# Order of the first loads and of ScalarE's first weight half in a decoder layer

## The chip, the cores and the metric

The kernel runs on the eight cores of one Trainium2 chip, each with its own copy of the program. Nothing is exchanged between cores. The metric is the device time of the slowest core in microseconds. Engines are named as in the profile: PE (TensorE matmul), PEld (its weight loads), DVE (VectorE), ACT (ScalarE), POOL (GpSimd) and SP (SyncE, which issues all loads here).

## What is computed

One decoder layer: a SwiGLU half step, two causal sparse-attention mixers with a gated merge, and a second SwiGLU half step, each modulated by a condition vector c. Only the beginning matters here:

```
c_act = jax.nn.silu(c)
mod = c_act @ w_ada[l] + b_ada[l]
sh1, sc1, g1, sh2, sc2, g2, sh3, sc3, g3 = jnp.split(mod, N_MOD, axis=-1)
f1 = swiglu(modulate(x, sh1, sc1), ffn1_w_in[l], ffn1_w_out[l])
x = layer_norm(ALPHA * x + 0.5 * g1[:, None, :] * f1, ln1_g[l], ln1_b[l])
```

with modulate(x, shift, scale) = x * (1 + scale) + shift. All arrays are float32; SEQ is 512, D_MODEL 1024, D_FF 2816.

## The kernel before

Every core computes the first half step for all 512 tokens and the later parts for its own 64. Feature columns lie on the 128 partitions, in DC = 8 chunks. The weights come from HBM as one stream of units, 128 x 1024 floats (512 KB) each, into a ring of buffers (raw).

For the first half step a product in float32 is made of three products of rounded halves: hi x hi, hi x lo and lo x hi. So each unit of weights is split: ACT copies raw into w_hi (rounded, L901 in copy, called by hi_until), DVE subtracts to get w_lo (L1205). The modulated input is treated alike: ACT makes tmp = xa * scale + shift (L937), then u_hi (L901), and DVE makes u_lo (L1254).

The first stage runs over k = 0 to 7, one chunk of input features at a time, with one unit of weights, "first" k, for eight output banks. For each k:
- DVE, in modulation(k), makes two blocks of the modulation (ada_block, L1228: a 128 x 1024 product with c_act with a running sum), adds the bias (L1263) and makes aff, the scale (L1264). That is mod_ready.
- ACT, in inputs(0, 0), waits for chunk k of x and for mod_ready, makes tmp and u_hi of the chunk, and then w_hi of unit k (hi_until(k)).
- DVE makes u_lo, then w_lo, and then goes to modulation(k + 1).
- PE waits for w_hi and u_hi, makes eight hi x hi products (L574), then waits for w_lo and u_lo and makes the sixteen others (L578, L579).

hi_until(u) makes every w_hi up to unit u that isn't made yet, in order, and waits for the unit's load and for a free one of the three w_hi buffers. All engines work through their instructions in the order of the program.

SP issues the loads in program order, all on one queue. At the start: two rows of c, then for each k the two blocks of w_ada (load_ada, 512 KB each, into a ring of four buffers ada; from the fifth on SP first waits for ada_done, the DVE block that frees the buffer), chunk k of x (256 KB, into xa) and unit k of the stream (load_unit, 512 KB). With k = 0 goes vec, the table of biases (60.5 KB). The eight groups hold some 14.7 MB. Then the stream goes on, with the further blocks of w_ada between its units.

Later, between about 394 and 408 us, the first half step is normalised and a second u is made (inputs(1, 2), used at L618), and from some 510 us on PE works through the rest of the stream (L547), which isn't split.

Of the kernel before, what the change touches and what calls it, by code (L numbers as in the profile page):

```python
# [166 lines left out]
def decoder_layer(nc, x_t, c_row, w_ada_t, vecs, consts, rope_tab, small_w, stream, out):  # L167
    ctx = ExitStack()
    with ctx:
# [3 lines left out]
        def sem(name):  # L173
            return ctx.enter_context(nc.semaphore(name))
# [33 lines left out]
        def at(name, kb, shape, dt=F32):  # L208
            return nc.alloc_sbuf_tensor_at(name, shape, dt, offset=int(arena + kb * 1024))
# [12 lines left out]
        xa = at("xa", 140, [P, DC, S])  # L222
# [65 lines left out]
        x_loaded, raw_loaded = loaded, [sem(f"raw_loaded{i}") for i in range(early)] + loaded  # L288
# [46 lines left out]
        def wait_lo(engine, u):  # L335

            engine.wait_ge(lo_ready_pool if u in POOL_LO else lo_ready, LO_COUNT[u])

        def wait_raw(engine, u):
            engine.wait_ge(raw_loaded[SLOT[u]], 16 * (NTH[u] + (SLOT[u] >= early)))  # L340

        def parts(u):
            s = PART_SLOT[SPLIT[u]]
            return w_hi[s], w_lo[s]
# [19 lines left out]
        def b_slot(b):  # L364
            return b % ADA_RING
# [6 lines left out]
        @block.sync  # L372
        def _(sp):
            def load_unit(u):
                v = BEFORE[u]
                if u == MORE_RAW["hidden"][0]:

                    sp.wait_ge(units_done, U[("kv", "small")])
                    sp.dma_start(cs_tab[:, :, :], rope_tab).then_inc(rope_loaded, 16)
                if u == MORE_RAW["xa"][0]:  # L380

                    sp.wait_ge(t_ready, DC)
                    sp.wait_ge(ub_ready, 2 * DC)
                    sp.wait_ge(res_ready, 1)
                if u == MORE_RAW["inputs"][0]:

                    sp.wait_ge(units_done, U[("kv", "vw")] + 1)
                    sp.wait_ge(us_ready, 1)
                if u == MORE_RAW["sources"][0]:

                    for s, n in ((logits_done, NI), (kv_up_done, 2), (v_turned, 2), (key_roped, 4), (q_roped, 3)):
                        sp.wait_ge(s, n)
                if u == MORE_RAW["tmp"][0]:

                    for s, n in ((s_done, N_ITEMS), (pv_done, len(PAIRS)), (y_ready, 2), (t_done, N_ITEMS)):
                        sp.wait_ge(s, n)
                if u == MORE_RAW["merged"][0]:

                    sp.wait_ge(m_gated, 1)
                    sp.wait_ge(units_done, U[("br", 0, 1, 1)] + 1)  # L400
                if v is not None:

                    if v in SPLIT:
                        wait_lo(sp, v)
                    else:
                        sp.wait_ge(units_done, v + 1)
                sp.dma_start(raw[SLOT[u]][:, :], stream[u]).then_inc(raw_loaded[SLOT[u]], 16)

            def load_ada(b):
                if b >= ADA_RING:  # L410
                    sp.wait_ge(ada_done, b - ADA_RING + 1)
                sp.dma_start(ada[b_slot(b)][:, :], w_ada_t[ADA_ORDER[b]]).then_inc(ada_loaded[b_slot(b)], 16)

            sp.dma_start(tmp[7][:1, :], c_row[:, :S]).then_inc(c_loaded, 16)
            sp.dma_start(tmp[6][:1, :], c_row[:, S:]).then_inc(c_loaded, 16)
            for k in range(DC):
                load_ada(2 * k)
                load_ada(2 * k + 1)
                if k == 0:
                    sp.dma_start(vec[:, :], vecs).then_inc(vec_loaded, 16)  # L420
                sp.dma_start(xa[:, k, :], x_t[:, k, :]).then_inc(x_loaded[k], 16)
                load_unit(k)
            b = 2 * DC
            for u in range(DC, UNITS):

                while u >= DC + ADA_LAG and b < NADA and b - 2 * DC <= max(2, ADA_PACE * (u - DC - RAW + 1)):
                    load_ada(b)
                    b += 1
                if u == DC + ADA_LAG + 2:
                    sp.dma_start(con[:, :], consts).then_inc(con_loaded, 16)  # L430
                    sp.dma_start(smw[:, :], small_w).then_inc(con_loaded, 16)
                load_unit(u)
            for n in range(2):
                sp.wait_ge(final_ready, n + 1)
                sp.dma_start(out[:, n * W // 2:(n + 1) * W // 2], zsq[:, n * W // 2:(n + 1) * W // 2]).then_inc(stored, 16)
            sp.wait_ge(stored, 32)
# [70 lines left out]
        def _(pe):  # L507
# [361 lines left out]
            for s, (_, w) in enumerate(STRIPS2):  # L869
                if s == 1:  # L870
                    pe.wait_ge(rows_ready, 2)
                    norm_row(3)
                if s >= 2:
                    pe.wait_ge(h_read, s - 1)
                for i in range(DC * w // UW):
                    if s == 0:
                        pe.wait_ge((u3_front, u3_back)[i % 2], i // 2 + 1)
                    own_pair(U[("hid2", s, i, 0)], U[("hid2", s, i, 1)], H_BANK[s % 2], us3, i, DC, w)
                    if s and i == 0:
                        turn_hidden(s - 1)  # L880
# [9 lines left out]
        def _(act):  # L890
# [9 lines left out]
            def copy(to, of, scale=1.0):  # L900
                return nc.scalar.activation(to, of, ACT.Copy, scale=scale)  # L901
# [3 lines left out]
            def hi_until(u_last):  # L905

                while next_hi[0] < len(SPLIT_UNIT) and SPLIT_UNIT[next_hi[0]] <= u_last:
                    s = next_hi[0]
                    u = SPLIT_UNIT[s]
                    wait_raw(act, u)  # L910
                    v = PART_BEFORE[s]
                    if v is not None:
                        act.wait_ge(units_done, SPLIT_UNIT[v] + 1)
                    copy(parts(u)[0][:, :], raw[SLOT[u]][:, :]).then_inc(hi_ready, 1)
                    next_hi[0] += 1
# [5 lines left out]
            def inputs(p, at):  # L921

                def hi(k):
                    act.wait_ge(ub_ready, p * DC + k + 1)
                    copy(u_hi[:, k, :], tmp_u[k % 4][:, :]).then_inc(uh_ready, 1)

                for k in range(DC):
                    if p == 0:
                        act.wait_ge(x_loaded[k], 16)
                        act.wait_ge(mod_ready, k + 1)  # L930
                    else:
                        act.wait_ge(t_ready, k + 1)
                    if k >= 4:

                        act.wait_ge(u_ready, p * DC + k - 3)
                    scale, shift = (aff[:, 0, k:k + 1], mod[:, k:k + 1]) if p == 0 else (aff[:, 0, k:k + 1], aff[:, 1, k:k + 1])
                    nc.scalar.activation(tmp_u[k % 4][:, :], xa[:, k, :], ACT.Identity, scale=scale, bias=shift).then_inc(ub_ready, 1)  # L937
                    if p == 0:
                        hi(k)
                        hi_until(k)  # L940
                    elif k:
                        hi(k - 1)
                if p:
                    hi(DC - 1)

            for n in range(2):
                act.wait_ge(c_spread, n + 1)
                nc.scalar.activation(c_act[:, n * S:(n + 1) * S], bank[n][:, :], ACT.Silu).then_inc(c_ready, 1)  # L948
            inputs(0, 0)


# [46 lines left out]
            nc.scalar.activation(tmp[3][:, :], tmp[3][:, :], ACT.Sqrt).then_inc(std_ready, 1)  # L998
            ahead(U[("out", 2, DC - 1)])
            inputs(1, 2)  # L1000

            def swap(to, of, rows, scale=1.0):
# [168 lines left out]
            for s, (_, w) in enumerate(STRIPS2):  # L1171
                if s:
                    gated(s - 1)
                if s == 1:
                    row_copy(3)
                act.wait_ge(units_done, U[("hid2", s, DC * w // UW - 1, 1)] + 1)
                if s >= 2:
                    act.wait_ge(h_turned, s - 1)
                copy(strip[s % 2][:, :w], H_BANK[s % 2][:, :w]).then_inc(h_read, 1)
# [5 lines left out]
        def _(dve):  # L1185
# [349 lines left out]
            for s, (_, w) in enumerate(STRIPS2):  # L1535
                n = w // P
                dve.wait_ge(sg_ready, s + 1)
                tt(hs[:, HC * s:HC * s + n, :], turned_part(bank[4 + s % 2], n, 1), sg[s % 2][:, :n, :], ALU.mult).then_inc(h2_ready, 1)
# [143 lines left out]
```

## Time and profile before

| | |
|---|---|
| median of 3 runs | 611.51 us (611.27 to 612.19) |
| profiled execution | 611.5 us, its slowest core (core 4) with a span of 609.5 us |
| spans of the eight cores | 606.5 to 609.5 us |
| PE busy | 570.4 us (94%) |
| DVE busy | 334.8 us (55%) |
| ACT busy | 206.9 us (34%) |
| loaded | 142.63 MB, mean 234 GB/s |

A span is the time from the first to the last instruction of a core. In a timeline a row begins with its start and its duration in us, and the bracket at its end gives the engine's idle time before it and what ended it. A DMA has two times: its issue by SP, and its landing, which is the issue plus the "us to landing". Two numbers of one engine's successive rows may overlap by about 0.1 us. L547 and the like are lines of the kernel before.

### The profile page before, as it was taken

How to read it: one execution, taken by the hardware profiler on the slowest of the kernel's cores; microseconds unless marked ns; L12 is line 12 of the kernel's file. 1: busy time of each engine (PE TensorE's matmuls, PEld its weight loads, DVE VectorE, ACT ScalarE, POOL GpSimd, SP SyncE). 2: the span in 40 equal slices, each digit the busy share in tenths (PEclk: the TensorE clock that was granted, in tenths of full speed). 3: DMA queues.
4: the chain of work that ended last, by engine and by line, in shares of the span. 5: the costliest groups of instructions: out<-in, count | busy, mean ns of one | idle time of the engine just before them, and what ended most of it. 6: DMA issues, size and time to landing. Idle time of an engine off the chain costs nothing.

```text
span 609.5 us, 7048 instructions; the slowest of 8 cores (606.5 to 609.5 us)
## 1 busy us (share of the span) xinstructions
PE 570.4 (94%) x2731; PEld 401.5 (66%) x2731; DVE 334.8 (55%) x530; ACT 206.9 (34%) x319; POOL 35.7 (6%) x42
## 2 busy tenths in 40 slices
PE   4988999999999999999999999589999999899994
PEld 2866788888888888888888878367555546433421
DVE  3666545755566565566557468785659783210002
ACT  3334553122232332212322233466344474331200
POOL 0000000000000000000000000324560000000000
PEclk9999999999999999999999999879999999999999
DMA  8999953856675776676679233509688999999991
GB/s 251 276 288 335 331 197 116 268 183 227 213 215 195 241 239 207 184 233 201 213 220 299 93 110 114 166 3 305 203 277 279 324 334 322 328 330 324 324 326 69
DMA packets 40069, 142.63 MB, mean 234 GB/s; under 512 B 4578, under 2 KB 4834, under 8 KB 40036
## 3 DMA queue, kind: packets, MB, share of 16 engines
q1 hardware_dynamic: 40036, 142.18, 73.1%
q8 instruction: 22, 0.36, 0.2%
q14 instruction: 11, 0.09, 0.1%
HBM read 141.90 MB, written 0.26 MB: 233 GB/s over the span
## 4 chain that ended last, share of the span: by engine, by line
PE 79%; DMA 8%; DVE 7%; ACT 3%; issue 2%; SPq 0%; DVEq 0%; ACTq 0%
PE bank L524 19%; PE bank L525 18%; PE bank L526 18%; PE bank L547 14%; DMA raw<-stream 5%; DMA xa<-x_t 2%; DVE ada L1228 1%; ACT w_hi L901 1%; PE bank L691 1%; DMA ada<-w_ada_t 1%; PE bank L782 1%; PE bank L762 1%; PE bank L819 1%; PE bank L558 1%; PE bank L741 1%
## 5 line engine op out<-in xcount | busy, mean ns | idle before, releaser
L1205 DVE TENSOR_TENSOR w_lo<-raw,w_hi 128x1024 fp32r<-128x1024 f32 x71 | 86.8, 1225 | 122.9 <-ACT w_hi L901 122.8
L901 ACT ACTIVATE w_hi<-raw 128x1024 fp32r<-128x1024 f32 x75 | 79.1, 1057 | 188.0 <-PE bank L526 173.5
L524 PE MATMUL bank<-u_hi,w_hi 128*128 128x512 f32 x336 | 131.6, 392 | 0.7 <-ACT tmp L957 0.7
L525 PE MATMUL bank<-u_lo,w_hi 128*128 128x512 f32 x336 | 131.0, 390 | 0.0
L526 PE MATMUL bank<-u_hi,w_lo 128*128 128x512 f32 x336 | 130.9, 390 | 0.0
L1228 DVE SCALAR_TENSOR_TENSOR ada<-ada,c_act 128x1024 f32<-128x1024 f32 x72 | 86.4, 1219 | 8.2 <-ACT c_act L948 7.1
L524 PEld LDWEIGHTS bank<-u_hi,w_hi 128*128 128x128 f32 x336 | 63.1, 188 | 17.6 <-issue 3.6
L526 PEld LDWEIGHTS bank<-u_hi,w_lo 128*128 128x128 f32 x336 | 63.1, 188 | 13.3
L525 PEld LDWEIGHTS bank<-u_lo,w_hi 128*128 128x128 f32 x336 | 63.1, 188 | 12.9
L524 PE MATMUL bank<-h_hi,w_hi 128*128 128x512 f32 x176 | 69.2, 393 | 1.2 <-DVE h_lo L1285 1.1
L525 PE MATMUL bank<-h_lo,w_hi 128*128 128x512 f32 x176 | 68.7, 390 | 0.0
L526 PE MATMUL bank<-h_hi,w_lo 128*128 128x512 f32 x176 | 68.6, 390 | 0.0
L524 PEld LDWEIGHTS bank<-h_hi,w_hi 128*128 128x128 f32 x176 | 33.0, 188 | 10.0 <-DVE h_lo L1285 2.4
L526 PEld LDWEIGHTS bank<-h_hi,w_lo 128*128 128x128 f32 x176 | 33.1, 188 | 7.0
L525 PEld LDWEIGHTS bank<-h_lo,w_hi 128*128 128x128 f32 x176 | 33.0, 188 | 6.7
L547 PE MATMUL bank<-raw,us 128*64 128x512 f32 (+1 forms) x124 | 33.1, 584 | 0.0
L574 PE MATMUL bank<-u_hi,w_hi 128*128 128x512 f32 x64 | 18.4, 435 | 12.1 <-ACT w_hi L901 12.1
L901 ACT ACTIVATE h_hi<-tmp 128x512 fp32r<-128x512 f32 x22 | 13.9, 633 | 37.5 <-DVE tmp L1281 37.5
L578 PE MATMUL bank<-u_lo,w_hi 128*128 128x512 f32 x64 | 25.1, 392 | 0.0
L579 PE MATMUL bank<-u_hi,w_lo 128*128 128x512 f32 x64 | 24.9, 390 | 0.0
L574 PEld LDWEIGHTS bank<-u_hi,w_hi 128*128 128x128 f32 x64 | 12.5, 205 | 18.7 <-ACT w_hi L901 16.2
L455 POOL TENSOR_TENSOR xa<-xa,tmp 128x512 f32<-128x512 f32 x4 | 5.2, 1317 | 314.8 <-ACT tmp L901 314.8
(266 smaller groups left out, 623.3 us busy)
## 6 DMA issues: line engine op xcount, KB each, us to landing
raw<-stream SPq DMA_DIRECT2D x127, 512.0 KB, 8.9
ada<-w_ada_t SPq DMA_DIRECT2D x72, 512.0 KB, 6.0
raw_inputs<-stream SPq DMA_DIRECT2D x20, 512.0 KB, 18.4
raw_xa<-stream SPq DMA_DIRECT2D x16, 512.0 KB, 14.6
raw_hidden<-stream SPq DMA_DIRECT2D x12, 512.0 KB, 14.0
raw_sources<-stream SPq DMA_DIRECT2D x8, 512.0 KB, 18.5
raw_tmp<-stream SPq DMA_DIRECT2D x8, 512.0 KB, 17.8
xa<-x_t SPq DMA_DIRECT2D x8, 256.0 KB, 12.2
```

The lines of the kernel that those rows point to most:

```text
L524: mm(psum[:, :], hi[:, w], x_hi[:, k, :], start=k == 0, stop=False)
L525: mm(psum[:, :], hi[:, w], x_lo[:, k, :], start=False, stop=False)
L526: last = mm(psum[:, :], lo[:, w], x_hi[:, k, :], start=False, stop=k == count - 1)
L547: last = mm(psum[rows_of(half), :w], x[:, k, :], raw[SLOT[u]][:, j * w:(j + 1) * w], start=k == 0, stop=k == chunks - 1)
L558: last = nc.tensor.transpose(to[:, c * P:(c + 1) * P], src[:, c * P:(c + 1) * P], ident)
L574: mm(bank[j][:, :], hi[:, cols[j]], u_hi[:, k, :], start=k == 0, stop=False)
L578: mm(bank[j][:, :], hi[:, cols[j]], u_lo[:, k, :], start=False, stop=False)
L579: last = mm(bank[j][:, :], lo[:, cols[j]], u_hi[:, k, :], start=False, stop=k == DC - 1)
L691: last = mm(bank[3][rows_of(t), :CHID], cmp_in[t][:, l, :, :].rearrange("p g i -> p (g i)"), raw[SLOT[U[("w1", t, i)]]][:, j * CHID:(j + 1 ...
L901: return nc.scalar.activation(to, of, ACT.Copy, scale=scale)
L1205: tt(lo[:, :], raw[SLOT[u]][:, :], hi[:, :].bitcast(F32), ALU.subtract).then_inc(lo_ready, 1)
L1228: nc.vector.scalar_tensor_tensor(out=w, in0=w, scalar=1.0, in1=c_act[:, :], op0=ALU.mult, op1=ALU.mult, accum_out=mod[:, a:a + 1]).then_in ...
```

## The change

Two edits. SP issues chunk k of x ahead of the two blocks of w_ada of the same k instead of behind them (and behind vec at k = 0); the unit of the stream stays last in its group. ACT makes w_hi of unit 0 before it waits for x and the modulation of chunk 0; the later call hi_until(0) in the loop then finds nothing left to make. For k = 1 to 7 ACT's order is as it was. No instruction is added or dropped.

```diff
--- before.py
+++ after.py
@@ -414,11 +414,11 @@
             sp.dma_start(tmp[7][:1, :], c_row[:, :S]).then_inc(c_loaded, 16)
             sp.dma_start(tmp[6][:1, :], c_row[:, S:]).then_inc(c_loaded, 16)
             for k in range(DC):
+                sp.dma_start(xa[:, k, :], x_t[:, k, :]).then_inc(x_loaded[k], 16)
                 load_ada(2 * k)
                 load_ada(2 * k + 1)
                 if k == 0:
                     sp.dma_start(vec[:, :], vecs).then_inc(vec_loaded, 16)
-                sp.dma_start(xa[:, k, :], x_t[:, k, :]).then_inc(x_loaded[k], 16)
                 load_unit(k)
             b = 2 * DC
             for u in range(DC, UNITS):
@@ -925,6 +925,8 @@
                     copy(u_hi[:, k, :], tmp_u[k % 4][:, :]).then_inc(uh_ready, 1)
 
                 for k in range(DC):
+                    if p == 0 and k == 0:
+                        hi_until(0)
                     if p == 0:
                         act.wait_ge(x_loaded[k], 16)
                         act.wait_ge(mod_ready, k + 1)
```

## Rows read from the trace of the kernel before

**Rows 1.** Spans of the cores, with the mean granted clock.

```profile
core 0: 608.4 us, clock 0.989
core 1: 608.2 us, clock 0.988
...
core 3: 607.8 us, clock 0.990
core 4: 609.5 us, clock 0.990
...
core 7: 608.2 us, clock 0.989
```

**Rows 2.** Core 4 by stretches (us, busy us and instructions).

```profile
core 4: us, PE busy (x) PEld busy (x) DVE busy (x) ACT busy (x) POOL busy (x), PEclk, DMA share, GB/s
...
13.00:66.00 53.00, 47.24 (x192) 36.69 (x192) 35.10 (x59) 18.89 (x23) 0.00 (x0) 1.00 0.99 306
396.00:411.00 15.00, 12.10 (x44) 9.03 (x45) 13.41 (x19) 9.54 (x15) 3.54 (x3) 0.79 0.01 2
480.00:560.00 80.00, 76.86 (x570) 36.16 (x571) 28.61 (x78) 34.83 (x79) 0.00 (x0) 1.00 1.00 329
```

**Rows 3.** PE's longest wait, core 4, 66 to 400 us (total, times, longest).

```profile
PE bank L618 <- DVE u_lo L1254: 10.0, 1, 10.0
```

**Rows 4.** Timeline of core 4 (start us, us, what, idle before): DVE, ACT, PE.

```profile
11.90 0.69 DVE L1254 TENSOR_TENSOR u_lo<-tmp,u_hi 128x512 fp32r<-128x512 f32 x1 [1.61 <-ACT u_hi L901]
12.85 1.23 DVE L1205 TENSOR_TENSOR w_lo<-raw,w_hi 128x1024 fp32r<-128x1024 f32 x1 [0.25 <-ACT w_hi L901]
13.99 1.22 DVE L1228 SCALAR_TENSOR_TENSOR ada<-ada,c_act 128x1024 f32<-128x1024 f32 x1
...
15.13 1.22 DVE L1228 SCALAR_TENSOR_TENSOR ada<-ada,c_act 128x1024 f32<-128x1024 f32 x1
...
10.39 0.81 ACT L937 ACTIVATE tmp<-xa,mod,aff 128x512 f32<-128x512 f32 x1 [3.33 <-DVE aff L1264]
...
11.77 1.04 ACT L901 ACTIVATE w_hi<-raw 128x1024 fp32r<-128x1024 f32 x1
...
12.87 3.78 PE L574 MATMUL bank<-u_hi,w_hi 128*128 128x512 f32 x8 [6.44 <-ACT w_hi L901]
...
20.22 1.98 PE L574 MATMUL bank<-u_hi,w_hi 128*128 128x512 f32 x8
...
25.78 1.69 PEld L574 LDWEIGHTS bank<-u_hi,w_hi 128*128 128x128 f32 x8 [0.39 <-ACT w_hi L901]
```

**Rows 5.** DMA issues at 3.38 us, core 4, and 3.52, core 1 (last: us to landing).

```profile
raw<-stream SPq DMA_DIRECT2D x1, 512.0 KB, 8.2
...
raw<-stream SPq DMA_DIRECT2D x1, 512.0 KB, 7.4
```

**Rows 6.** Timeline of core 0: DVE, then ACT; the DMA issue at 38.23.

```profile
13.09 0.69 DVE L1254 TENSOR_TENSOR u_lo<-tmp,u_hi 128x512 fp32r<-128x512 f32 x1 [3.17 <-ACT u_hi L901]
14.87 1.23 DVE L1205 TENSOR_TENSOR w_lo<-raw,w_hi 128x1024 fp32r<-128x1024 f32 x1 [1.09 <-ACT w_hi L901]
16.01 1.22 DVE L1228 SCALAR_TENSOR_TENSOR ada<-ada,c_act 128x1024 f32<-128x1024 f32 x1
...
11.58 0.81 ACT L937 ACTIVATE tmp<-xa,mod,aff 128x512 f32<-128x512 f32 x1 [4.49 <-DMA xa<-x_t]
...
13.78 1.06 ACT L901 ACTIVATE w_hi<-raw 128x1024 fp32r<-128x1024 f32 x1 [0.73 <-DMA raw<-stream]
18.93 0.82 ACT L937 ACTIVATE tmp<-xa,mod,aff 128x512 f32<-128x512 f32 x1 [4.09 <-DVE aff L1264]
...
57.64 0.81 ACT L937 ACTIVATE tmp<-xa,mod,aff 128x512 f32<-128x512 f32 x1 [4.02 <-issue]
...
xa<-x_t SPq DMA_DIRECT2D x1, 256.0 KB, 8.4
```

**Rows 7.** Core 4: ACT timeline at k = 1 and 7; DMA issues at 29.68, 36.40.

```profile
16.84 0.81 ACT L937 ACTIVATE tmp<-xa,mod,aff 128x512 f32<-128x512 f32 x1 [4.03 <-DVE aff L1264]
...
57.71 0.82 ACT L937 ACTIVATE tmp<-xa,mod,aff 128x512 f32<-128x512 f32 x1 [4.01 <-issue]
...
xa<-x_t SPq DMA_DIRECT2D x1, 256.0 KB, 13.5
...
xa<-x_t SPq DMA_DIRECT2D x1, 256.0 KB, 13.8
```

**Rows 8.** Core 1: the DMA issue at 30.06, and ACT timeline.

```profile
xa<-x_t SPq DMA_DIRECT2D x1, 256.0 KB, 14.3
...
44.43 0.82 ACT L937 ACTIVATE tmp<-xa,mod,aff 128x512 f32<-128x512 f32 x1 [4.53 <-DMA xa<-x_t]
...
57.99 0.82 ACT L937 ACTIVATE tmp<-xa,mod,aff 128x512 f32<-128x512 f32 x1 [4.02 <-issue]
```

## The prediction

> **What bounds the kernel now.** I read the spans of all cores first [rows 1]: they lie within 3 us of each other, and core 4 is the slowest, with 609.5 us in an execution that took 611.5 us. So 2.0 us lie around the span, and that execution is at the median of the runs shown (611.51). Next the table by stretches [rows 2]: from 13 to 66 us, the stage that the change touches, TensorE is busy 47.2 of 53 us while the DMA engines are busy 0.99 of it, at 306 GB/s. From 396 to 411 us they are nearly idle (2 GB/s): every buffer is full and the loads wait for TensorE. From 480 to 560 us they are full again (1.00, 329 GB/s). Between 66 and 400 us TensorE waits for one thing of any size, 10.0 us before the second normalisation's u [rows 3], an event that follows from its own earlier work. So a shift of the first stage's end goes through to the end of the kernel one for one: the queue of loads is empty at about 400 us and starts again from TensorE.
>
> The first stage itself is read from the timeline of core 4 [rows 4]. For one chunk k a loop goes from engine to engine: DVE makes two modulation blocks (1.14 us from start to start) and aff, ACT makes tmp and u_hi, DVE makes u_lo and w_lo and only then starts the blocks of the next k. From tmp's start to u_lo's start 1.51 us pass, then on core 4 another 0.95 until w_lo (it waits for w_hi), then 1.14 until the next block. On core 0, where nothing lands late after k = 0, tmp starts at 18.93 for k = 1 and at 57.64 for k = 7 [rows 6]: six periods of 6.45 us. There is no slack in this loop, so what delays u_lo(0) delays tmp(7), w_hi(7) and TensorE's last eight products of the stage. TensorE isn't in it: its k = 0 takes from 12.87 to 20.22 us on core 4, and k = 1 is done 0.39 us before 25.78, where it waits for w_hi(2): 5.2 us, less than a period [rows 4].
>
> **The ACT half of the change: w_hi(0) ahead of input chunk 0.** It is ready to run when raw(0) has landed. That load is issued at 3.38 us on core 4 and lands 8.2 us later, at 11.58 [rows 5]; tmp started at 10.39 and w_hi had 11.77, so before the change w_hi followed u_hi and the landing was just hidden. ACT works in order: tmp(0), u_hi(0) and thus u_lo(0) now wait behind raw(0). The amount of data ahead of raw(0) in the queue is the same in both orders, so I take its landing as unchanged.
> - Core 4: w_hi 11.6 to 12.68 (1.04 to 1.06 long [rows 4, 6]), u_lo at 12.68 + 1.51 = 14.19 in place of 11.90. What comes back: w_lo no longer waits for w_hi and follows u_lo after some 0.61 in place of 0.95. Next block at 14.19 + 0.61 + 1.14 = 15.94 in place of 13.99: **+1.95**.
> - Core 0: raw(0) is what w_hi waited for, until 13.78 [rows 6]. w_hi ends at 14.84, u_lo at 16.35 in place of 13.09, next block at 18.10 in place of 16.01: **+2.1**. Here x(0) was late too (tmp waited for it until 11.58), and w_lo lost 1.09 us to w_hi; both are in the difference.
> - Read in the same way, cores 3, 5 and 6 look like core 0 (+2.1 each), cores 1, 2 and 7 like core 4 (+1.4, +1.7, +1.7).
> - TensorE's first eight products need u_hi and w_hi: they start with u_hi's end, about 14.2, in place of 12.87 on core 4. It is not worth anything: k = 0 then ends at 21.6 and k = 1 at 26.8, before w_hi(2) (25.8 in the rows, 27.7 then). If raw(0) had landed before the modulation was ready, TensorE would start 1.0 us earlier instead, and the loop would gain only the 0.34 us of w_lo.
>
> **The SP half: x(k) ahead of ada(2k) and ada(2k+1).** No bytes are added. In each group the last of the two blocks now lands where x(k) landed, and the 256 KB in front of them are x. After the block's landing a whole block (1.71 us from its start to tmp's start: 15.13 and 16.84 [rows 4, 7]) lies in front of tmp, where x needed none. For k = 0: on core 4 ada(1) lands some 0.7 to 1.2 us later, tmp could start at about 11.3, still hidden behind w_hi(0), 12.68. If that cover were gone it would cost 0.9 us. The issue of x(k) is no longer behind SP's wait for a free ada buffer (ada_done); behind that wait stand ada and raw as before, in the same order, and nobody waits for SP, as loads land 7 to 15 us after their issue. POOL's queue isn't touched. vec lands behind the two blocks in both orders, and DVE's bias addition, which needs it, comes after both.
>
> For k > 0 it decides whether a late start is absorbed. On core 4 tmp(1) to tmp(7) took 57.71 - 16.84 = 40.87 us [rows 7], 2.15 more than six periods: that is starvation, at x(4), raw(4), x(5), raw(5) and ada of k = 6. A later start meets less of it, but the moved landings count 1.71 us earlier:
> - Core 4: tmp(5) would be at 16.84 + 1.95 + 4 x 6.45 = 44.59, its second block at 42.88; x(5) was issued at 29.68 and landed after 13.5, at 43.18 [rows 7]: +0.30. For k = 6: block at 49.63, x(6) landed at 36.40 + 13.8 = 50.20: +0.57. tmp(7) at 58.36 in place of 57.71: **+0.65**.
> - Core 1: block of k = 5 at 42.3, x(5) landed at 30.06 + 14.3 = 44.36 [rows 8], so tmp(5) 46.07 and tmp(7) 58.97 in place of 57.99: **+1.0** (its tmp(1) stood at 16.85 and is taken at +1.4). Cores 2 and 7 give +0.7 and +1.7 in this way.
> - Core 0: block of k = 6 at 51.5, x(6) landed at 38.23 + 8.4 = 46.6 [rows 6]. No starvation, all of **+2.1** stays. So with 3, 5 and 6.
>
> **The sum.** Core 0: 608.4 + 2.1 = 610.5; core 4: 609.5 + 0.65 = 610.2; core 3: 609.9; core 7: 609.9; core 1: 609.2. The slowest is at 610.5, with 2.0 around it 612.5. The mean of the eight shifts is 1.55 us. Which core has the longest rest changes from one execution to the next, and then the median moves by the mean shift: 611.5 + 1.55 = 613.05. I take the middle, **612.8**, with 612.2 to 613.4 for this case alone.
>
> **A page's rule beside it.** [rows 7] show loads landing 13.5 and 13.8 us after issue, and [rows 6] ACT idle for raw. The Trainium skill, page "DMA: Bandwidth & Descriptors", section "Rules for kernel authors", says to issue a DMA early and to wait for its semaphore late; the ACT half does the opposite with raw(0), which speaks against the change, and the rows agree. The same page's "Specifications" puts a core's share of HBM at about 358 GB/s; a group of 1.84 MB would by that figure take 5.1 us (an estimate from the page), under the period, so nothing would be absorbed, which is rival A. The row's 306 GB/s makes it 6.0 us.
>
> **Rivals.**
> - A, nothing is absorbed. Landings are tied to when the buffers come free, so with a later loop they come later too, and starvation stays as it is. For it: SP does wait for ada_done. Against: loads queue for 7 to 15 us, which hides that wait. Core 4 then has 609.5 + 1.95 = 611.45, the execution **613.5**.
> - B, the start costs less. x(0) was the slow load on core 0 (tmp waited for it until 11.58), and in front of the queue it may overlap with the start of the others, so that raw(0) lands about 1 us earlier on cores 0, 3, 5 and 6; these have +1.1, core 4 keeps +0.65. Slowest core 4 at 610.2 and core 0 at 609.5; by core 4 612.2, by the mean of the shifts (1.05) 612.6, and some less where core 4 isn't slowest: **612.1**, within 0.2%.
> - C, faster. raw(0) lands before the modulation is ready (it decides from about 10.3 us on, 1.3 us earlier than on core 4 and 3.4 than on core 0), w_hi(0) is hidden, and x in front takes away the stalls: core 0 loses 1.58 (x) + 0.73 (raw) + 0.34, core 4 up to 2.15 + 0.34. The slowest is then near 607.4: **609.4**. Against it: the earliest landing of raw(0) on any core is core 1's, issued at 3.52 and landed after 7.4, at 10.9 [rows 5], and the DMA engines are full in this stage.
> - That the change doesn't do what it says is possible for x alone: on cores 1, 2, 4 and 7 x(0) was never waited for, so its move brings nothing there. That is in the forecast.
>
> **How the numbers follow.** Forecast 0.52, A 0.20, B 0.21, C 0.07. What a measurement of this kernel can tell is about 0.2%, here 1.2 us: faster is under 610.3, slower over 612.7. The forecast's own range lies on both sides of that bound: 0.32 of its 0.52 over it, 0.20 under. Slower 0.32 + 0.20 = 0.52; same 0.20 + 0.21 = 0.41; faster 0.07. The range 611.5 to 614.0 leaves out C and the ends of A and B, about 0.2.
>
> **What the profile after would show.** Right: on ACT the first w_hi starts between 11 and 14 us, waiting for raw, and tmp(0) right behind it without a wait; u_lo(0) about 2 to 3 us later than before; w_lo(0) without idle time; no waits of ACT for xa after k = 0, and a few of DVE for ada at k = 4 to 6 in their place on the starved cores; tmp(7) at 58 to 60 us. Wrong if raw(0) lands before 10.3 us, if tmp(7) starts where it did, or if it starts later and the span doesn't follow.

## The result and the profile after

The changed kernel takes **613.28 us** (median of 16 executions), the kernel before 611.67 in the same comparison: a ratio of 1.0027, 95% interval 1.0019 to 1.0034, or +1.6 us. The profiled execution of the changed kernel took 612.7 us, with 610.7 us for its slowest core, again 2.0 us around the span. In many executions of the later experiments some cores had a mean granted clock near 0.965 or 0.957 in place of 0.99, which made the time some 6 or 10 us longer, so a time given there "at 0.99", "at 0.965" or "at 0.957" is the median over the executions in which the lowest of the cores' clocks was near that value, for both kernels on one chip. The spans of some cores, beside [rows 1]:

```profile
core 0: 608.9 us, clock 0.988
core 1: 610.5 us, clock 0.988
...
core 4: 610.7 us, clock 0.986
...
core 7: 608.7 us, clock 0.990
```

The mean of the eight went from 607.7 to 609.7 us. Core 4 by stretches, in the columns of [rows 2]:

```profile
13.00:66.00 53.00, 46.76 (x188) 36.70 (x189) 35.86 (x60) 20.62 (x26) 0.00 (x0) 1.00 0.98 308
396.00:411.00 15.00, 11.13 (x36) 8.53 (x37) 14.53 (x21) 10.34 (x16) 2.43 (x3) 0.66 0.03 4
480.00:560.00 80.00, 76.69 (x574) 36.78 (x573) 30.06 (x81) 35.85 (x81) 0.00 (x0) 1.00 1.00 329
```

TensorE has four products fewer between 13 and 66 us (188 in place of 192), as the stage now ends behind 66 us; the loads are as full as before (0.98, 308 GB/s), they still come to rest at 400 us, and the tail from 480 us on is the same to 0.2 us. So the loss is made in the first stage and carried through. Its start on core 4, where [rows 4] show the same instructions of before (the line numbers behind the added lines are two higher):

```profile
12.58 1.06 ACT L901 ACTIVATE w_hi<-raw 128x1024 fp32r<-128x1024 f32 x1 [5.66 <-DMA raw<-stream]
13.54 0.80 ACT L939 ACTIVATE tmp<-xa,mod,aff 128x512 f32<-128x512 f32 x1
...
15.03 0.69 DVE L1256 TENSOR_TENSOR u_lo<-tmp,u_hi 128x512 fp32r<-128x512 f32 x1 [3.45 <-ACT u_hi L901]
15.64 1.22 DVE L1207 TENSOR_TENSOR w_lo<-raw,w_hi 128x1024 fp32r<-128x1024 f32 x1
16.77 1.22 DVE L1230 SCALAR_TENSOR_TENSOR ada<-ada,c_act 128x1024 f32<-128x1024 f32 x1
...
15.14 3.75 PE L574 MATMUL bank<-u_hi,w_hi 128*128 128x512 f32 x8 [8.86 <-ACT u_hi L901]
```

w_hi(0) now comes first, when raw(0) has landed at 12.54, and tmp(0) follows it at a distance of 0.96 us with no other wait. u_lo(0) starts at 15.03 in place of 11.90, w_lo(0) directly behind it, and the first block of k = 1 at 16.77 in place of 13.99. TensorE's first products start with u_hi(0), as the bracket says, at 15.14 in place of 12.87.

Core 0, beside [rows 6]:

```profile
11.24 1.06 ACT L901 ACTIVATE w_hi<-raw 128x1024 fp32r<-128x1024 f32 x1 [4.26 <-DMA raw<-stream]
12.21 0.80 ACT L939 ACTIVATE tmp<-xa,mod,aff 128x512 f32<-128x512 f32 x1
...
13.70 0.69 DVE L1256 TENSOR_TENSOR u_lo<-tmp,u_hi 128x512 fp32r<-128x512 f32 x1 [3.08 <-ACT u_hi L901]
14.31 1.22 DVE L1207 TENSOR_TENSOR w_lo<-raw,w_hi 128x1024 fp32r<-128x1024 f32 x1
16.22 1.23 DVE L1230 SCALAR_TENSOR_TENSOR ada<-ada,c_act 128x1024 f32<-128x1024 f32 x1 [0.70 <-DMA ada<-w_ada_t]
...
18.10 1.23 DVE L1230 SCALAR_TENSOR_TENSOR ada<-ada,c_act 128x1024 f32<-128x1024 f32 x1 [0.65 <-DMA ada<-w_ada_t]
```

Here raw(0) landed at 11.2, 2.5 us earlier than in the trace of before, and still the first block of k = 1 starts 0.2 us later (16.22 for 16.01). In place of a wait for w_hi there are two idle times of 0.70 and 0.65 us, both ended by the landing of a block. That DVE waits for the blocks of k = 1 is new.

The end of the stage on core 4, beside [rows 7] (tmp(1), tmp(7), and ACT's first silu, which starts when TensorE has finished the stage):

```profile
19.63 0.81 ACT L939 ACTIVATE tmp<-xa,mod,aff 128x512 f32<-128x512 f32 x1 [4.63 <-DVE aff L1266]
...
58.89 0.81 ACT L939 ACTIVATE tmp<-xa,mod,aff 128x512 f32<-128x512 f32 x1 [4.02 <-issue]
...
67.20 0.60 ACT L959 ACTIVATE tmp<-bank 128x512 f32<-128x512 f32 x1 [3.98 <-PE bank L579]
```

From tmp(1) to tmp(7) 39.26 us pass, 0.56 over six periods of 6.45, where it was 2.15 before.

### The profile page after: what moved, and what is told of

The parts are those of the page before. It is cut to its first block, busy times and chain, and to the rows that moved or that the text cites. A ratio compares the mean times of both kernels' runs of the same rounds, so it can differ in the third digit from the quotient of the medians.

```text
span 610.7 us, 7047 instructions; the slowest of 8 cores (608.7 to 610.7 us)
## 1 busy us (share of the span) xinstructions
PE 571.4 (94%) x2730; PEld 402.8 (66%) x2731; DVE 334.4 (55%) x530; ACT 206.7 (34%) x319; POOL 35.2 (6%) x42
## 4 chain that ended last, share of the span: by engine, by line
PE 80%; DVE 4%; DMA 3%; ACT 2%; issue 2%; DVEq 0%; another core or an unknown queue 0%; ACTq 0%
PE bank L524 19%; PE bank L526 18%; PE bank L525 18%; PE bank L547 14%; DMA raw<-stream 3%; PE bank L691 1%; PE bank L782 1%; PE bank L762 1%; PE bank L618 1%; PE bank L819 1%; PE bank L619 1%; PE bank L620 1%; PE bank L558 1%; ACT w_hi L901 1%; DVE tmp L1349 1%
## 5 line engine op out<-in xcount | busy, mean ns | idle before, releaser
L524 PEld LDWEIGHTS bank<-u_hi,w_hi 128*128 128x128 f32 x336 | 63.1, 188 | 17.6 <-issue 3.6
L526 PEld LDWEIGHTS bank<-u_hi,w_lo 128*128 128x128 f32 x336 | 63.1, 188 | 13.2
L525 PEld LDWEIGHTS bank<-u_lo,w_hi 128*128 128x128 f32 x336 | 63.1, 188 | 12.9
## 6 DMA issues: line engine op xcount, KB each, us to landing
raw_hidden<-stream SPq DMA_DIRECT2D x12, 512.0 KB, 14.2
```

The costliest lines, as they stand in the source:

```text
L524: mm(psum[:, :], hi[:, w], x_hi[:, k, :], start=k == 0, stop=False)
L525: mm(psum[:, :], hi[:, w], x_lo[:, k, :], start=False, stop=False)
L526: last = mm(psum[:, :], lo[:, w], x_hi[:, k, :], start=False, stop=k == count - 1)
```

## Experiments

The time is the maximum of eight cores, and which core is the slowest changes from one execution to the next. The stage's end is told apart better, so each kernel is read in its trace by five numbers, each the **mean over the eight cores**: the starts of u_lo(0), of the first block of k = 1 and of tmp(7), DVE's idle time for ada from k = 1 on, and the end of the stage, which is the start of ACT's first silu. Differences are taken from the mean of the two traces of the kernel before (stage end 65.31), unless said otherwise. Five of the nine kernels have two traces, which differ by 0.1 to 0.7 us in the last column, and four have one. So a difference of less than about 0.7 us in that column says nothing.

| Kernel | u_lo(0) | block of k = 1 | idle for ada | tmp(7) | stage end |
|---|---|---|---|---|---|
| before | 12.55 | 14.92 | 0.27 | 57.29 | 65.62 |
| before, second trace | 12.23 | 14.85 | 0.00 | 56.68 | 65.00 |
| changed | 14.55 | 16.54 | 0.95 | 59.00 | 67.33 |
| changed, second trace | 14.29 | 16.17 | 0.52 | 58.29 | 66.61 |
| SP half alone | 12.69 | 15.51 | 1.83 | 58.49 | 66.82 |
| SP half alone, second trace | 12.76 | 15.86 | 1.55 | 58.19 | 66.51 |
| ACT half alone | 14.69 | 16.43 | 0.00 | 57.99 | 66.31 |
| ACT half alone, second trace | 14.58 | 16.32 | 0.00 | 57.87 | 66.19 |
| x(0) alone ahead | 12.76 | 14.85 | 0.00 | 57.05 | 65.38 |
| x(1) to x(7) ahead | 12.50 | 14.92 | 1.15 | 57.95 | 66.27 |
| ACT half, raw(0) loaded first | 14.21 | 15.95 | 0.00 | 57.51 | 66.04 |
| before, late by two products | 12.39 | 17.13 | 0.00 | 58.68 | 67.00 |
| block ahead | 12.35 | 14.62 | 4.93 | 54.67 | 63.13 |
| block ahead, second trace | 12.21 | 14.99 | 3.62 | 54.03 | 62.65 |

The stage itself hardly feels the lower mean clock: from tmp(7) to the stage's end 8.3 us pass on the mean in the traces of before and also in the first one of the SP half alone, where every core had 0.957 to 0.968. In experiment 3 two cores were at a granted clock of 0.81 in this stretch and took 9.2 us.

**1. The SP half alone**

```diff
             for k in range(DC):
+                sp.dma_start(xa[:, k, :], x_t[:, k, :]).then_inc(x_loaded[k], 16)
                 load_ada(2 * k)
...
-                sp.dma_start(xa[:, k, :], x_t[:, k, :]).then_inc(x_loaded[k], 16)
                 load_unit(k)
```

> The SP half alone: x(k) is issued ahead of the two blocks of w_ada, ACT's order is as before. My theory (the cost is mostly w_hi(0) in front of tmp(0) behind raw(0)): tmp(0) some 0.2 us later than before on the mean of the cores, w_hi(0) just behind u_hi(0), DVE idle for ada at k = 1 on about half the cores (0.5 to 1.5 us), tmp(7) later by 0.5 to 1.0 us, mean of the spans +0.5 to +1.0, time 612.0 to 612.7. Rival (the loads make the cost): all of the change's +1.6 us, 613.3. Rival (x ahead relieves the waits for x): mean of the spans below that of before, time under 611.4.

Measured: stage end 66.82, +1.5 us. The ratio of the times, 1.0003 (0.9969 to 1.0038), mixes executions at several clocks; at 0.957 the time is 620.8 us in place of 619.2, +1.6. That is more than my theory allowed, and near the rival. DVE on core 2, which is done with w_lo(0) half a microsecond later than in the trace of before:

```profile
12.68 0.69 DVE L1254 TENSOR_TENSOR u_lo<-tmp,u_hi 128x512 fp32r<-128x512 f32 x1 [1.61 <-ACT u_hi L901]
13.62 1.23 DVE L1205 TENSOR_TENSOR w_lo<-raw,w_hi 128x1024 fp32r<-128x1024 f32 x1 [0.26 <-ACT w_hi L901]
17.26 1.22 DVE L1228 SCALAR_TENSOR_TENSOR ada<-ada,c_act 128x1024 f32<-128x1024 f32 x1 [2.41 <-DMA ada<-w_ada_t]
...
18.58 1.22 DVE L1228 SCALAR_TENSOR_TENSOR ada<-ada,c_act 128x1024 f32<-128x1024 f32 x1
```

DVE is idle for 2.41 us until the first block of k = 1 has landed. Such idle times are on every core, 1.1 to 2.7 us in sum; 57% of them are at k = 1, on four cores, the rest at k = 2 to 4.

> The SP half alone again, for the same reason. Theory: DVE idle for ada by 1 to 2 us a core, most of it at k = 1, stage end +1.0 to +1.5 us, time +0.15 to +0.25%. Rival (the first run was a chance of its chip): no idle time for ada beyond 0.3 us, stage end within 0.4 us of before.

Measured: idle 1.55 us, stage end 66.51, +1.2; at 0.965 615.9 us in place of 614.6 (the overall ratio, 1.0101 with 1.0045 to 1.0158, mixes the clocks). As the theory had it: four fifths of the idle time are at k = 1, the rest at k = 2 to 4.

**2. The ACT half alone**

```diff
                 for k in range(DC):
+                    if p == 0 and k == 0:
+                        hi_until(0)
                     if p == 0:
```

> The ACT half alone: w_hi(0) ahead of tmp(0), loads in the order of before. My theory: raw(0) lands where it did (11 to 14 us by core), tmp(0) starts 1.1 us behind it, u_lo(0) some 2.4 us later than before on the mean of the cores, the first block of k = 1 1.8 us later, of which up to 0.5 is absorbed by less starvation: mean of the spans +1.3 to +1.8, time 612.8 to 613.4. Rival (the loads make the cost): within 0.5 us of before, 611.2 to 612.1.

Measured: stage end 66.31, +1.0, less than the 1.3 to 1.8 of the expectation. The first block of k = 1 is 1.5 us late, so half a microsecond is absorbed by k = 7. The ratio 1.0000 (0.9946 to 1.0054) is inconclusive; at 0.957 the time is 620.1 us (two executions) in place of 619.2.

> The ACT half alone again, since the chip of its first run disturbed two to all of the cores. Theory: tmp(0) starts 0.96 us behind w_hi(0) on every core, no DVE idle time for ada, stage end +0.7 to +1.3 us, time +0.1 to +0.25%. Rival (the SP half is all of the change): within 0.3 us of before.

Measured: stage end 66.19, +0.9; at 0.99 610.0 us in place of 608.7, while the ratio over all is 0.9992 (0.9952 to 1.0031). ACT on core 1, one of the four where raw(0) landed late:

```profile
14.18 1.06 ACT L901 ACTIVATE w_hi<-raw 128x1024 fp32r<-128x1024 f32 x1 [7.15 <-DMA raw<-stream]
15.14 0.80 ACT L939 ACTIVATE tmp<-xa,mod,aff 128x512 f32<-128x512 f32 x1
...
21.23 0.81 ACT L939 ACTIVATE tmp<-xa,mod,aff 128x512 f32<-128x512 f32 x1 [4.63 <-DVE aff L1266]
...
59.93 0.82 ACT L939 ACTIVATE tmp<-xa,mod,aff 128x512 f32<-128x512 f32 x1 [4.02 <-issue]
```

tmp(0) is 0.96 us behind w_hi(0), and from tmp(1) to tmp(7) there are exactly six periods (38.70 us): once late, nothing starves it. So the stage's end follows raw(0): 64.3 to 64.8 us on the four cores where raw(0) landed by 10.7 us (0, 2, 5 and 6), 67.6 to 68.3 where it landed after 13.5. Most of this is still there in the spans of the same trace:

```profile
core 0: 603.5 us, clock 0.989
core 1: 607.0 us, clock 0.988
core 2: 603.4 us, clock 0.987
core 3: 605.5 us, clock 0.988
```

The four late cores end at 606.4 us on the mean, the four others at 603.6: 2.8 us, where the ends of their stages are 3.3 us apart.

**3. The ACT half with raw(0) loaded first**

```diff
+            load_unit(0)
             for k in range(DC):
                 load_ada(2 * k)
...
-                load_unit(k)
+                if k:
+                    load_unit(k)
```

> The ACT half, with raw(0) as the first load behind the rows of c and the other loads in the order of before: w_hi(0) is hidden, and what was a wait for raw(0) becomes a wait for ada and x(0), which land 512 KB later. My theory (what costs is raw(0)'s landing plus 1.06 us of w_hi, not ACT's order as such): w_hi(0) ends before 8 us, x(0) lands at 11 to 14 us, tmp(0) starts there, 1.1 us earlier than with the ACT half alone; mean of the spans +0.3 to +0.9, time 611.9 to 612.5. Rival (ACT's order costs wherever raw(0) is): as the ACT half alone. Rival (hiding w_hi wins): time under 611.2.

Measured: u_lo(0) at 14.21, stage end 66.04, +0.7, between the ACT half and before; 0.2 of it come from the two cores with the clock of 0.81, so that little is left to tell it from before. tmp(0) starts 0.4 to 0.5 us earlier than with the ACT half alone, not 1.1. ACT on core 0:

```profile
7.05 1.05 ACT L903 ACTIVATE w_hi<-raw 128x1024 fp32r<-128x1024 f32 x1
13.48 0.81 ACT L941 ACTIVATE tmp<-xa,mod,aff 128x512 f32<-128x512 f32 x1 [5.38 <-DMA xa<-x_t]
```

w_hi(0) is made at 7 us, in time that ACT had to spare. tmp(0) waits for x(0) instead on four cores, and on the others for aff, whose blocks also land later. The cover that the change lacks can be had, but the 512 KB that buy it push x(0) back to where raw(0) was (12.3 us on the mean, raw(0) 12.2 and 12.1 with the ACT half alone). The ratio, 0.9998 (0.9935 to 1.0061), tells nothing; at 0.957 the time is 619.3 us (three executions) in place of 619.2.

**4. A late start and nothing else**

```diff
                 lo_until(k)
+                if k == 0:
+                    for n in range(2):
+                        tt(h_lo[:, 2 * n:2 * n + 2, :].rearrange("p a b -> p (a b)"), c_act[:, :], c_act[:, :], ALU.mult)
```

> The kernel before with two additional DVE products of 128x1024 into unused memory between w_lo(0) and the blocks of k = 1: the loop is late by 2 x 1.14 = 2.3 us from k = 1 on, and TensorE's k = 0 and everything before is as it was. My theory (the start of the stage goes through to the end, less what starvation absorbs): tmp(1) +2.3 us, tmp(7) +1.6 to +2.3, mean of the spans the same as tmp(7), time 613.1 to 613.8. Rival (the tail or the loads absorb a late start): below +0.8 us, under 612.4.

DVE on core 2:

```profile
15.25 1.22 DVE L1205 TENSOR_TENSOR w_lo<-raw,w_hi 128x1024 fp32r<-128x1024 f32 x1 [1.50 <-ACT w_hi L901]
16.39 2.35 DVE L1273 TENSOR_TENSOR h_lo<-c_act 128x1024 fp32r<-128x1024 f32 x2
18.67 1.22 DVE L1228 SCALAR_TENSOR_TENSOR ada<-ada,c_act 128x1024 f32<-128x1024 f32 x1
```

The two products take 2.28 us. Measured: first block of k = 1 +2.25 us, tmp(7) +1.7, stage end +1.7. After the stage's end the six cores at a clock of 0.99 need 539.9 us, the six of the second trace of before on another chip 539.8, and at 0.957 the time is 621.5 us in place of 619.2, +2.3. So what is late at the end of the stage is late at the end of the kernel; the absorption, 0.6 us, is all in the stage.

**5. The kernel before again, for its trace**

> The kernel before, unchanged, for a trace beside those of the experiments. Both theories: the mean over the cores of the first stage's end (ACT's first silu) near 65.6 us, as in its first trace; if it differs by more than 0.7 us, differences between single traces of that size say nothing.

Measured: stage end 65.00, 0.6 us under the first trace. It isn't the same cores that start late: in the first trace u_lo(0) is after 12.7 us on cores 0, 3, 5 and 6, here on 0, 3, 4 and 6. Both times it is one core of each pair of neighbours (last section).

**6. x(0) alone, and all but x(0)**

```diff
             for k in range(DC):
+                if k == 0:
+                    sp.dma_start(xa[:, k, :], x_t[:, k, :]).then_inc(x_loaded[k], 16)
                 load_ada(2 * k)
...
-                sp.dma_start(xa[:, k, :], x_t[:, k, :]).then_inc(x_loaded[k], 16)
+                if k:
+                    sp.dma_start(xa[:, k, :], x_t[:, k, :]).then_inc(x_loaded[k], 16)
```

> Only x(0) is issued ahead of its blocks; x(1) to x(7) and ACT as before. Theory revised after the loads alone (stage end +1.2 us, DVE idle for ada 1.8 us): the cost comes where a block lands last in its group and DVE is already waiting, which is k = 1 above all. Then x(0) alone costs little, as x(0) and its blocks sit before raw(0) in either order: stage end within 0.5 us of before. Rival (it is x(0) in front of ada(0) and ada(1)): +0.8 us or more.

Measured: no idle time for ada, stage end 65.38, +0.1 over the mean of the two traces and +0.4 over the one of the same chip: nothing that this can tell from zero. The ratio is 1.0032 (0.9989 to 1.0076), and the times contradict each other: +1.5 us at 0.99 (four executions), -0.4 at 0.965. At k = 1 core 0 shows the wait that the order of before has when the loads are slow, one for x:

```profile
11.23 0.81 ACT L940 ACTIVATE tmp<-xa,mod,aff 128x512 f32<-128x512 f32 x1 [4.32 <-DVE aff L1267]
...
18.77 0.81 ACT L940 ACTIVATE tmp<-xa,mod,aff 128x512 f32<-128x512 f32 x1 [5.12 <-DMA xa<-x_t]
```

The other kernel has the two conditions turned round (`if k:` ahead, `if k == 0:` behind).

> x(1) to x(7) are issued ahead of their blocks, x(0) and ACT as before. Revised theory: this holds most of the cost of the SP half: DVE idle for ada by 1 to 2 us a core, stage end +0.7 to +1.2 us. Rival: no idle time of DVE for ada, stage end within 0.3 us of before.

Measured: stage end 66.27, +1.0 over the mean, +1.3 over the trace of the same chip, and a ratio of 1.0043 (0.9996 to 1.0090), which mixes the clocks: at 0.965 the time is 615.6 us in place of 615.9. The idle times are on four of the cores only, at k = 2 to 5, the greatest on core 5:

```profile
20.93 1.23 DVE L1231 SCALAR_TENSOR_TENSOR ada<-ada,c_act 128x1024 f32<-128x1024 f32 x1 [0.84 <-DMA ada<-w_ada_t]
...
28.66 1.23 DVE L1231 SCALAR_TENSOR_TENSOR ada<-ada,c_act 128x1024 f32<-128x1024 f32 x1 [1.09 <-DMA ada<-w_ada_t]
...
37.20 1.23 DVE L1231 SCALAR_TENSOR_TENSOR ada<-ada,c_act 128x1024 f32<-128x1024 f32 x1 [1.89 <-DMA ada<-w_ada_t]
```

So by the end of the stage most of the cost of the SP half comes from x(1) to x(7), and x(0) alone has none that can be told; the times do not confirm it. And the place is another than the revised theory had: no core waits for the blocks of k = 1 here, while with the whole half 57 and 79% of the idle time are there. The waits at k = 1 appear only when x(0) and the later chunks are both ahead; the last section shows which landing they follow.

**7. The changed kernel again**

> The changed kernel itself, on one chip with both of its halves. Theory: both halves cost, and not by their sum, as the late start of the ACT half leaves the blocks more time to land: mean stage end +1.5 to +2.2 us over the kernel before, time about +0.25%.

Measured: stage end 66.61, +1.3, a little less than expected (the two traces together +1.7); at 0.965 616.4 us in place of 614.6. None of its executions was at 0.99, so the overall ratio of 1.0115 (1.0056 to 1.0173) is no measure of the change. The halves alone gave +1.4 and +0.9, 2.3 together, and both at once 1.7. The sum isn't reached: with the late start of the ACT half DVE asks later for the blocks of k = 1, and the idle time for ada is 0.5 to 0.9 us in place of 1.5 to 1.8.

**8. One block of the next chunk made in DVE's idle time**

If the loop through DVE and ACT sets the stage, shortening it must pay. DVE idles 1.6 us in every k while ACT makes tmp and u_hi. From the kernel before:

```diff
             def modulation(k):

-                for n in range(2):
+                for n in range(1 if k >= 4 else 2):
                     ada_block()
...
             for k in range(DC):
+                if 3 <= k < DC - 1:
+                    ada_block()
                 input_lo(0, k)
```

> An attempt at a faster kernel, from before: for k = 3 to 6 DVE makes the first modulation block of k + 1 in the 1.6 us in which it waits for u_hi(k). If the loop through DVE and ACT sets the stage, its period falls from 6.45 to some 5.3 us where the block has landed, and then the loads set it: tmp(7) 1 to 3 us earlier, stage end -1 to -3 us, time 608.5 to 610.5. Rival (the loads set the stage already, DVE only waits earlier): within 0.5 us of before.

Measured: stage end 63.13, -2.2 us; the ratio 1.0016 (0.9971 to 1.0061) over all clocks says nothing, at 0.99 the time is 607.6 us in place of 609.0, at 0.965 613.7 in place of 615.9.

> The attempt at a faster kernel again: the block of k + 1 made while DVE waits for u_hi(k), k = 3 to 6. If the gain of the first run's stage end (0.9 us on the mean, 1.5 to 2 us on the better cores) is real, time -0.15 to -0.4% against before. Rival (chance): within 0.1%.

Measured: stage end 62.65, -2.7 us (the expectation's 0.9 us for the first run is a misreading; it was 2.2); 607.49 us (12 executions), ratio **0.9956**, 0.9914 to 0.9998. The whole interval is below 1, but the two kernels have different shares of executions at each clock. At 0.99 the time is 606.6 us in place of 608.7, at 0.965 612.5 in place of 614.6: some 2 us less at either. DVE on core 1, around u_lo of k = 4:

```profile
36.36 0.15 DVE L1264 TENSOR_SCALAR aff<-mod 128x1 f32<-128x1 f32 x1
36.43 1.22 DVE L1228 SCALAR_TENSOR_TENSOR ada<-ada,c_act 128x1024 f32<-128x1024 f32 x1
...
38.11 0.69 DVE L1254 TENSOR_TENSOR u_lo<-tmp,u_hi 128x512 fp32r<-128x512 f32 x1 [0.45 <-ACT u_hi L901]
39.06 1.23 DVE L1205 TENSOR_TENSOR w_lo<-raw,w_hi 128x1024 fp32r<-128x1024 f32 x1 [0.26 <-ACT w_hi L901]
40.20 1.22 DVE L1228 SCALAR_TENSOR_TENSOR ada<-ada,c_act 128x1024 f32<-128x1024 f32 x1
```

The block of k = 5 (36.43) stands in the gap, u_lo(4) still follows u_hi with 0.45 us of idle time, and only one block stands between w_lo(4) and the next aff. The period is 5.3 us. Where the loads are slow, DVE now waits for them; core 0 of the same trace:

```profile
30.89 1.23 DVE L1228 SCALAR_TENSOR_TENSOR ada<-ada,c_act 128x1024 f32<-128x1024 f32 x1 [1.54 <-DMA ada<-w_ada_t]
...
38.25 1.23 DVE L1228 SCALAR_TENSOR_TENSOR ada<-ada,c_act 128x1024 f32<-128x1024 f32 x1 [2.86 <-DMA ada<-w_ada_t]
...
45.01 1.23 DVE L1228 SCALAR_TENSOR_TENSOR ada<-ada,c_act 128x1024 f32<-128x1024 f32 x1 [2.25 <-DMA ada<-w_ada_t]
...
50.27 1.23 DVE L1228 SCALAR_TENSOR_TENSOR ada<-ada,c_act 128x1024 f32<-128x1024 f32 x1 [0.75 <-DMA ada<-w_ada_t]
```

Its four idle times are 7.4 us in sum, and still its stage ends at 63.4 us. The spans of that trace are 599.8 to 604.3 us.

## Why the prediction was right, and where it wasn't

The forecast was 612.8 us, slower by 1.3; measured are 613.28 and +1.6, in the range and on the side that had the larger chance. The path (a later start of the stage that goes through to the end) was right. Where a good part of the cost arises was not, and that the number came out so near is in part luck.

- **The place and the size of the sum.** It gave a mean shift of 1.55 us over the cores and 613.05 by it; tmp(7) moved by 1.7 between the first traces, the stage's end by the same, and the median by 1.6. The sum by single cores (core 0 slowest, 612.5) was the poorer one, and taking the middle of the two cost 0.25 us: which core starts late changes between two traces of one kernel (experiment 5), so "core 0-like" and "core 4-like" were kinds of starts and not of cores.
- **The ACT half.** w_hi(0) waits for raw(0), tmp(0) follows, w_lo(0) loses its wait: all in the trace, with 0.96 us from w_hi to tmp. The landing of raw(0) taken as unchanged was 12.4 us on the mean before and 12.1 after. The forecast had the block of k = 1 later by 1.9 us on the mean; with this half alone it is 1.5, and 0.9 to 1.0 of it reach the stage's end.
- **The step that failed: what the SP half does at k = 1 to 3.** The prediction checked the moved landings of the blocks from k = 4 on, where the trace of before had starvation, and called core 0 free of it. It never put the landing of the two blocks of k = 1 beside the time at which DVE wants them. Core 0 idles 1.35 us there, and 60% of all idle time for ada in that trace is at k = 1. Of the waits at k = 4 to 6 that the forecast priced, the two of core 4 (+0.30, +0.57) did not come, and only core 3 has any. With the SP half alone the end moves by 1.2 to 1.5 us, at least as much as with the ACT half alone (0.9 to 1.0), while the forecast had a late start from the ACT half only. It came out near because the two costs do not add: both at once are 1.7 us at the stage's end and not 2.3.
- **Why a block behind x costs more than x behind the blocks.** Both orders bring the same bytes, but the last load of a group is needed 1.71 us earlier if it is a block. That was in the prediction, and two cores with the same late landing bear it out. With x(0) alone ahead, x(1) lands on core 0 at 18.7 us and tmp(1) starts at 18.77 (experiment 6). With the SP half alone, the second block of k = 1 lands on core 2 at 18.6, and tmp(1) starts at 20.30. That the landings stay where they were is not so: the unit of k = 1, raw(1), lands at 18.3 to 19.0 us on the mean in the five traces with x(0) ahead, and at 17.6 to 17.9 in the nine others, behind the same bytes.
- **One for one to the end.** Nearly so. Between the first traces the stage's end moved by 1.7 us, the mean of the spans by 2.0 and the median by 1.6. In experiment 4 1.7 us at tmp(7) are 1.7 at the stage's end and 2.3 in the time at 0.957. Between the cores of one trace in experiment 2, 3.3 us at the stage's end are 2.8 at the end of the kernel.
- **Rival A** (nothing absorbed, 613.5) is nearest in time and yet wrong as a mechanism: with a late start and no other change 0.6 of 2.25 us is absorbed. In the changed kernel nothing is, in sum (+1.6 at the first block of k = 1, +1.7 at tmp(7)), because new waits for blocks come in. **Rival B** had half of it: on the cores that it names, 0, 3, 5 and 6, raw(0) landed 0.7 to 2.6 us earlier, but on cores 1, 4 and 7 about 1 us or more later, and on the mean only 0.4 earlier. **Rival C** is out: the earliest raw(0) came at 11.1 us, after the modulation was ready. Experiment 3 put it ahead of that, and it didn't win.
- **The rule of the Trainium skill** ("DMA: Bandwidth & Descriptors", "Rules for kernel authors": issue early, wait late) held in its direction for the ACT half: waiting for raw(0) in front of tmp(0) cost 0.9 to 1.0 us by itself. By the figure of about 358 GB/s a core (same page, "Specifications") the groups would land in 5.1 us, an estimate from the page; the trace of the changed kernel has 308 GB/s on core 4 and idle time for ada on all cores.

## To carry to other kernels

Before loads are put into another order, set the landing of each moved load beside the time at which its consumer asks for it, for the first passes of the loop as well as for those that starve already. Of two loads that are needed for one result, the one with the longer work behind it goes first. An instruction that is moved ahead into idle time is free only if its input has landed by then; on an engine that works in order it otherwise holds up what the idle time was a wait for. The idle time of the engine that closes the loop was the better place: one block of the next pass made there, in four of the passes, took 1.4 us off the time in one run and 2.1 in the other (at 0.99), 0.2 to 0.35%.

## What was not expected of the hardware

In 13 of the 14 traces four of the eight cores have a delay of mostly 2 to 3 us among their first loads, and the four others don't. It is always one core of each pair (0 and 1, 2 and 3, 4 and 5, 6 and 7); which one of the pair it is can change from trace to trace. In the trace of experiment 3 five cores are late. The order of the loads decides on which load it falls:

| Order of the loads (traces) | raw(0) lands, us | second block of k = 1 behind raw(0), us |
|---|---|---|
| before and ACT half alone (4) | 10.2 to 11.6 on four cores, 12.9 to 14.4 on four | 2.5 to 3.6 |
| x(1) to x(7) ahead (1) | 10.6 to 11.0 on four, 13.2 to 14.7 on four | 3.1 to 3.7 |
| x(0) alone ahead (1) | 11.2 to 12.6 | 2.5 to 3.2 |
| SP half alone and changed (4) | 10.8 to 12.7 | 3.1 to 4.0 on four, 5.4 to 7.0 on four |

With x(0) behind its blocks the delay is there when raw(0) lands. With x(0) in front, raw(0) lands without it on every core, and the delay falls behind raw(0): on the blocks of k = 1 with the SP half, on x(1) with x(0) alone ahead (5.7 to 6.5 us behind raw(0) on four cores, 3.1 to 4.0 on the others). This late landing is what DVE waits for at k = 1 with the whole SP half, and it is absent with either part of it alone. An example of the block that lands late, core 7 of the kernel before, raw(0) (issued at 3.49) and the second block of k = 1 (issued at about 4.4), the last number being the us to landing:

```profile
raw<-stream SPq DMA_DIRECT2D x1, 512.0 KB, 7.8
...
ada<-w_ada_t SPq DMA_DIRECT2D x1, 512.0 KB, 9.7
```

and in the changed kernel, issued at 3.28 and about 5.2, with x(1) between them:

```profile
raw<-stream SPq DMA_DIRECT2D x1, 512.0 KB, 8.9
...
ada<-w_ada_t SPq DMA_DIRECT2D x1, 512.0 KB, 13.1
```

The block landed some 2.9 us behind raw(0) before (11.3 and 14.2), and 6.1 us behind it after (12.2 and 18.3, where DVE starts on it). The 256 KB of x(1), which are 0.9 us at the 308 GB/s of the stage, don't explain this: with x(1) to x(7) ahead and x(0) not, x(1) is in front of the same block, which lands 3.1 to 3.7 us behind raw(0) on all eight cores. What picks the core of a pair, and why x(0) in front moves the delay, stays open.
